# Taking an expert's result out of PSUM behind the third tile of the next expert

### Which function is being tuned?

```python
def _swiglu(h, w_gu, w_down):
    g, u = jnp.split(h @ w_gu, 2, axis=-1)
    return (jax.nn.silu(g) * u) @ w_down

def _moe(h, w_router, b_router, w_gu, w_down):
    ...
    out = jnp.zeros_like(h)
    for e in range(N_EXPERTS):
        out = out + combine[..., e:e + 1] * _swiglu(h, w_gu[e], w_down[e])
    return out
```

### What was edited?

ScalarE's `y_hi(0)` and VectorE's `y_lo(.., 0)` move from the end of an expert's loop body to behind the third tile (i = 2) of the next one; for the last expert they stand behind the loop. The two that stood ahead of the loop are gone: the first expert takes zeros at its own third tile. The eight shares on TensorE move from tiles 0 to 3 and 6 to 9 to tiles 4 to 7 and 10 to 13, the additions from tiles 2 to 5 and 8 to 11 to tiles 7 to 10 and 13 to 16, and taking bank 7 from tile 5 to tile 10. The weights are turned at tile 16 instead of 11 and used at tile 19 instead of 13. The gather goes from the seventh to the fifth down tile, the turning of its result from the ninth to the seventh.

```diff
@@ -813,7 +813,6 @@
             def experts(rnd):
                 B = (NE + 1) * rnd
                 a.wait_ge(s_round_clear, rnd + 1)
-                y_hi(0)
                 gathered(B)
                 gathered_hi(B)
                 with a.Fori(0, NE) as e0:
@@ -825,7 +824,10 @@
                             a.wait_ge(s_tile_done, e * (2 * TILES_E) + (2 * (SPLIT_AT_M + i - SPLIT) + p + 1))
                             a.activation(whi[:, i % SPLIT, c0:c0 + HALF], ring[:, (T_MOE + i) % RING, c0:c0 + HALF], ACT.Copy
                                          ).then_inc(s_split_hi, 1)
-                        if i == 5:
+                        if i == 2:
+                            a.wait_ge(s_tile_done, e * (2 * TILES_E) + 2 * SPLIT_AT_M)
+                            y_hi(0)
+                        if i == 10:
                             a.wait_ge(s_share_done, (e0 + B) * 8 + 4)
                             y_hi(1)
                         if i == 36:
@@ -843,9 +845,8 @@
                             a.wait_ge(s_eact_turned, e * 7 + (j + 1))
                             a.activation(actTh[:, 4 * j:4 * j + 4, :], ps[:, 4 + j % 2, :].rearrange("p (k s) -> p k s", k=4),
                                          ACT.Copy).then_inc(s_eactT_hi, 1)
-                    a.wait_ge(s_tile_done, e * (2 * TILES_E) + 2 * (SPLIT_AT_M + TILES_E))
-                    a.wait_ge(s_scatter_ready, e + 1)
-                    y_hi(0)
+                a.wait_ge(s_tile_done, (NE * rnd + NE) * (2 * TILES_E) + 2 * SPLIT_AT_M)
+                y_hi(0)
                 a.wait_ge(s_share_done, (B + NE) * 8 + 4)
                 y_hi(1)
 
@@ -1409,7 +1410,6 @@
                 v.memset(slotw, 0.0)
                 v.memset(DT[:].bitcast(F32), 0.0).then_inc(s_round_clear, 1)
                 matrices(rnd, 0, base)
-                y_lo(B, 0)
                 gathered_lo(B)
                 with v.Fori(0, NE) as e0:
                     e = e0 + NE * rnd
@@ -1419,13 +1419,15 @@
                             v.wait_ge(s_split_hi, e * (2 * TILES_E) + (2 * (SPLIT_AT_M + i) + p + 1))
                             v.tensor_tensor(wlo[:, i % SPLIT, c0:c0 + HALF], ring[:, (T_MOE + i) % RING, c0:c0 + HALF],
                                             whi[:, i % SPLIT, c0:c0 + HALF].bitcast(F32), ALU.subtract).then_inc(s_lo_ready, 1)
-                        if 2 <= i <= 5:
-                            add_share(e0 + B, i - 2)
-                        if i == 5:
+                        if i == 2:
+                            y_lo(e0 + B, 0)
+                        if 7 <= i <= 10:
+                            add_share(e0 + B, i - 7)
+                        if i == 10:
                             y_lo(e0 + B, 1)
-                        if 8 <= i <= 11:
-                            add_share(e0 + B, i - 4)
-                        if i == 13:
+                        if 13 <= i <= 16:
+                            add_share(e0 + B, i - 9)
+                        if i == 19:
                             v.wait_ge(s_weights_turned, e + 1)
                             v.tensor_scalar(DT[:], ps[:, 7, 0:NTOK], 0.0, None, ALU.is_gt)
                             v.tensor_reduce(slotw, ps[:, 7, 0:NTOK], AX, ALU.add).then_inc(s_scatter_ready, 1)
@@ -1444,7 +1446,7 @@
                             v.wait_ge(s_eactT_hi, e * 7 + (j + 1))
                             v.tensor_tensor(actTl[:, 4 * j:4 * j + 4, :], ps[:, 4 + j % 2, :].rearrange("p (k s) -> p k s", k=4),
                                             actTh[:, 4 * j:4 * j + 4, :].bitcast(F32), ALU.subtract).then_inc(s_eactT_lo, 1)
-                    y_lo(e0 + (B + 1), 0)
+                y_lo(B + NE, 0)
                 for c in range(DC):
                     if c == 4:
                         y_lo(B + NE, 1)
@@ -1989,11 +1991,11 @@
                                 if kc % 2 == 1:
                                     ins.then_inc(s_tile_done, 1)
                                 if kc % 4 == 3:
-                                    if i < 4:
-                                        share(e0 + B, i)
-                                    if 6 <= i < 10:
-                                        share(e0 + B, i - 2)
-                                    if i == 11:
+                                    if 4 <= i < 8:
+                                        share(e0 + B, i - 4)
+                                    if 10 <= i < 14:
+                                        share(e0 + B, i - 6)
+                                    if i == 16:
                                         pe.wait_ge(s_share_added, (e0 + B) * 8 + 8)
                                         for t, (t0, m) in enumerate(TOK):
                                             ins = pe.transpose(ps[:, 7, t0:t0 + m], Dw[0:m, t, :], ident[0:m, 0:m])
@@ -2004,9 +2006,9 @@
                     for i in range(14):
                         if i == 4:
                             turn(6)
+                        if i == 5:
+                            gather(e0 + (B + 1))
                         if i == 7:
-                            gather(e0 + (B + 1))
-                        if i == 9:
                             turn_gathered(e0 + (B + 1))
                         hi = whi[:, (28 + i) % SPLIT, :].rearrange("p (k n) -> p k n", k=2)
                         lo = wlo[:, (28 + i) % SPLIT, :].rearrange("p (k n) -> p k n", k=2)
```

### What does the profiler show before the change?

The page is one execution under the profiler, slowest core; times in us unless marked ns, Lnnn a source line. Parts: engine busy times, 40 slices in busy tenths (PEclk is TensorE's granted clock), DMA queues, the critical chain, the costliest instruction groups (busy, mean ns, idle before and its releaser), DMA issues.

```text
span 2323.2 us, 31307 instructions
## 1 busy us (share of the span) xinstructions
PE 2054.6 (88%) x10715; PEld 1627.2 (70%) x10715; DVE 1523.6 (66%) x2051; ACT 1172.3 (50%) x1333; POOL 14.9 (1%) x26
## 2 busy tenths in 40 slices
PE   5888899869647899989769999999999999999994
PEld 3555533745536899989757878787887878787883
DVE  6656511267422545445649889797988889797984
ACT  4445300124311333333228778686877778686771
POOL 0000000100000000000000000000000000000000
PEclk9999999558878999999979999999999999999996
DMA  9788722200457755434309989898998989898970
GB/s 280 250 282 281 253 73 80 64 0 1 135 166 204 280 174 165 163 128 146 114 34 317 359 301 382 288 367 302 345 354 300 386 288 374 290 357 303 346 301 23
DMA packets 262794, 537.68 MB, mean 231 GB/s; under 512 B 14876, under 2 KB 56068, under 8 KB 262438
## 3 DMA queue, kind: packets, MB, share of 16 engines
q1 hardware_dynamic: 258514, 520.34, 63.6%
q0 software_dynamic: 1984, 13.45, 1.7%
q10 hardware_dynamic: 2196, 2.61, 0.4%
HBM read 533.32 MB, written 11.35 MB: 234 GB/s over the span
## 4 chain that ended last, share of the span: by engine, by line
PE 78%; DVE 7%; SPq 5%; issue 4%; ACT 2%; DMA 2%; POOL 0%; ACTq 0%; DVEq 0%; PEldq 0%; POOLq 0%
PE ps L2021 13%; PE ps L1476 13%; PE ps L1986 9%; PE ps L1988 9%; PE ps L1987 9%; PE ps L1827 5%; PE ps L1829 5%; PE ps L1828 5%; SPq L520 3%; SPq L521 2%; PE ps L1934 1%; PE ps L1707 1%; DVE alo L873 1%; PE ps L1970 1%; DMA ring<-in_w_ada 1%
## 5 line engine op out<-in xcount | busy, mean ns | idle before, releaser
L1420 DVE TENSOR_TENSOR wlo<-ring,whi 128x1024 fp32r<-128x1024 f32 x672 | 787.0, 1218 | 76.7 <-ACT whi L826 60.7
L826 ACT ACTIVATE whi<-ring 128x1024 fp32r<-128x1024 f32 x672 | 695.2, 1059 | 139.1 <-PE ps L1988 111.6
L1986 PE MATMUL ps<-whi,XTh 128*128 128x512 f32 x896 | 362.0, 404 | 35.8 <-DVE wlo L1420 35.8
L1988 PE MATMUL ps<-whi,XTl 128*128 128x512 f32 x896 | 356.1, 397 | 0.0
L1987 PE MATMUL ps<-wlo,XTh 128*128 128x512 f32 x896 | 356.0, 397 | 0.0
L1986 PEld LDWEIGHTS ps<-whi,XTh 128*128 128x128 f32 x896 | 172.6, 193 | 72.1 <-issue 39.1
L1988 PEld LDWEIGHTS ps<-whi,XTl 128*128 128x128 f32 x896 | 172.2, 192 | 38.0
L1987 PEld LDWEIGHTS ps<-wlo,XTh 128*128 128x128 f32 x896 | 173.1, 193 | 32.9
L1238 DVE TENSOR_TENSOR flo<-ring,fhi 128x2048 fp32r<-128x2048 f32 x42 | 96.2, 2291 | 138.0 <-ACT fhi L633 138.0
L633 ACT ACTIVATE fhi<-ring 128x2048 fp32r<-128x2048 f32 x42 | 80.4, 1914 | 174.7 <-PE ps L1829 174.7
L873 DVE TENSOR_TENSOR alo<-ring,ahi 128x2048 fp32r<-128x2048 f32 x48 | 109.4, 2281 | 76.3 <-ACT ahi L626 76.0
(11 more groups left out here) (332 smaller groups left out, 3151.7 us busy)
## 6 DMA issues: line engine op xcount, KB each, us to landing
ring<-in_w_moe_gu SPq DMA_DIRECT2D x224, 1024.0 KB, 6.9
ring<-in_w_moe_down SPq DMA_DIRECT2D x112, 1024.0 KB, 7.5
ring<-in_w_ada SPq DMA_DIRECT2D x48, 1024.0 KB, 8.0
ring<-in_w_ff_gu SPq DMA_DIRECT2D x28, 1024.0 KB, 5.2
ring<-in_cache_cmp_kv SPq DMA_DIRECT2D x128, 128.0 KB, 4.0
ring<-in_cache_sel_kv SPq DMA_DIRECT2D x128, 128.0 KB, 2.1
ring<-in_w_ff_down SPq DMA_DIRECT2D x14, 1024.0 KB, 5.1
ring<-in_w_conv_in SPq DMA_DIRECT2D x12, 1024.0 KB, 5.1
```

Of the source, the lines that this page charges most:

```text
L826: a.activation(whi[:, i % SPLIT, c0:c0 + HALF], ring[:, (T_MOE + i) % RING, c0:c0 + HALF], ACT.Copy).then_inc(s_split_hi, 1)
L1420: v.tensor_tensor(wlo[:, i % SPLIT, c0:c0 + HALF], ring[:, (T_MOE + i) % RING, c0:c0 + HALF], whi[:, i % SPLIT, c0:c0 + HALF].bitcast(F32) ...
L1986: pe.matmul(out, XTh[:, kc, :], hi, start=kc == 0, stop=False)
L1988: ins = pe.matmul(out, XTl[:, kc, :], hi, start=False, stop=kc == 7)
```

### What were the times without the change?

| | us |
|---|---|
| median of 3 runs (2324.63 to 2326.43) | 2325.89 |
| the profiled execution's own time | 2325.1 |
| its span | 2323.2 |
| PE busy, share of the span | 2054.6 (88%) |
| PE weight loads busy | 1627.2 (70%) |
| DVE (VectorE) busy | 1523.6 (66%) |
| ACT (ScalarE) busy | 1172.3 (50%) |
| `wlo` subtraction, one half tile (672 of them) | 1.218 |
| `whi` copy, one half tile (672 of them) | 1.059 |

### Did it help?

Run time went down by 1.7%.

The changed kernel takes 2286.9 us (median of 4 runs, 2285.07 to 2288.55) against 2325.86 us for the kernel before on the same chip: a ratio of 0.9833, 95% interval 0.9816 to 0.985, so 39 us less. The page of the changed kernel begins so; the last row is that of an expert's first weight product (`whi` by `XTh`), with the idle time before it at the end.

The account below looks back on a forecast made before the run. TensorE was taken to set the expert stage's pace, stopping only between experts. Stops of 31 us plus slow clock of 16 make 47, less 5 for short waits, about 42 us gained: 2284 us, range 2272 to 2304.

Parts of the forecast that it names:

- The stops: Between two experts TensorE's first matmul stands 4.48 us idle; seven boundaries make about 31 us, which should all go.
- The slow clock behind them: After each boundary stop matmuls last 0.63 us instead of 0.39 for some 5.5 us; 16 us over seven should go.
- The gather and the prologue: The prologue's two operations leave and the earlier gather saves ScalarE waits that TensorE never feels: counted as nothing.
- DMA: At the boundaries DMA loses about 6.5 us per expert of its 7 us of idle time there.
- The waits that come back: Shares now need VectorE two tiles ahead instead of one; 5 us taken off for short waits.
- The way to the other side: Three shares per expert each wait 2.9 us, 70 us lost, ending at 2349 us; slower by over 0.2%: 0.05.

### Why was the prediction right, but for one term?

The main cause of the measured gain is that TensorE no longer stops between two experts. Before, ScalarE had to wait for the old expert's last product, take one PSUM bank and only then split the next expert's first tile; at each of the seven boundaries TensorE stood 4.48 us idle and then ran its next 7 to 12 matmuls at about half speed, one every 0.43 us instead of every 0.23. With the bank taken behind the split of the third tile both are gone: with this part of the change alone the kernel takes 2282.64 us against 2324.46, and with all the other parts but not this one 2333.27.

- **The stops: forecast 31 us, found 31.4 of idle time.** Seven waits of 4.48 us are in the trace before, none in the one after. From the start of the old expert's last product to that of the new one's first it was 4.87 us at each and is 0.23 now, so seven stops gave back 32.5 us.
- **The slow clock behind them: forecast 16 us, found 16.8.** Before, an expert's first sixteen matmuls took 5.05 and 5.06 us behind two of the seven stops and 5.90 to 6.37 us behind the other five, from the first start to that of the seventeenth. At the fast level they would take 3.45 us: an estimate from the first twelve in the trace after (2.72 us) and the next four in the trace before, behind a stop whose slow stretch was over by then (0.73 us). That makes 1.6 us at two boundaries and 2.4 to 2.9 us at five. After the change the matmuls on both sides of the boundary are alike and the granted clock is 1.00. The Trainium skill's page "TensorE: Matmul & The Clock Gate" (section "Wait — 56ns, not 53.3ns?") gives 426.7 ns from start to start for 512 columns at 1.2 GHz and about 216 ns at 2.4 GHz; the trace agrees for the slow level (0.43 us) and shows 0.227 us for the fast one, where the measurement decides.
- **The gather and the prologue: counted as nothing, and the gather is nothing.** With the gather put back two tiles the kernel takes 2287.01 us, as with it moved. ScalarE's 31 us of waits in seven experts vanish or return without any effect on the time. The prologue's part was not run by itself. Its two operations only moved to the first expert's third tile (ScalarE and VectorE have as many operations as before), and the start of the expert stage does not follow them: its first product came at 1221.59 us before and 1220.65 us after the change, but at 1220.39 us with all of the change except the taking of the bank, where the two stand in the prologue, and at 1222.76 us with only the taking of the bank moved, where they don't.
- **DMA: thought to cost a little, cost nothing.** It had a third of its time free at the boundaries and uses that now (370 GB/s instead of 231 over the first boundary), but no wait of an engine is put down to a transfer in the expert stage (1400 to 2222 us), before or after.
- **The waits that come back: forecast 5 us, found 11. This term missed.** The place was named rightly: the shares, the products that spread an expert's result over the tokens, now need VectorE two tiles ahead instead of one. The size was taken too small, and the prediction spread it over short waits of all kinds. It is one wait per expert: the second share waits 1.04 us for the first addition, since that stands behind the splits of tile i = 7, and these come late behind a table load (1.28 us) and a silu on ScalarE. The table load was not in the sum. With the first four additions one tile earlier, ahead of those splits, the wait is gone and the kernel takes 2275.25 us. Counted by whole experts (126.43 against 125.07 us), the wait cost 1.36 us in each, 10.9 us in eight. That it is the table load which tips it was not run by itself: by an estimate from the rows, 1.28 us earlier the addition would have been done before TensorE was ready for the second share at 1366.28, and the last four shares, whose additions stand around a silu without a load, wait for nothing.
- **The way to the other side: three shares that each wait 2.9 us, and 2349 us in the end.** It was wrong in number and length. One of the three waits, for 1.04 us, and VectorE makes up the rest in the tiles between; it had 19.93 us of 20 in a window in the middle of an expert, but less than that around the shares' new place (18.25).

So the sum was 47 less 5, and by the traces it is 49 (32.5 and 16.8) less 11. With the 0.9 us by which the expert stage began earlier in the second trace that gives 39.3 us, against 38.6 us between the two spans; the last 0.7 us was not traced. That the forecast of 42 us came within 3 of the measured 39 is in part luck: the gain was taken some 2 us too small and the new wait 6 us too small, and the two partly cancel.

The table load deserves a line of its own, as it stood in the old stop as well. ScalarE's and VectorE's rows of the kernel before, right behind the taking of the bank at 1349.18:

```profile
1349.89 1.28 ACT L826 ACT_TABLE_LOAD   x1
1351.18 6.74 ACT L826 ACTIVATE whi<-ring 128x1024 fp32r<-128x1024 f32 x7
```

```profile
1352.27 6.90 DVE L1420 TENSOR_TENSOR wlo<-ring,whi 128x1024 fp32r<-128x1024 f32 x6 [1.61 <-ACT whi L826]
```

So the stop was 0.69 us for taking the bank, 1.28 us for the load, 1.06 us for the first `whi`, 1.22 us for its `wlo`, with hand-overs 4.48 us. The Trainium skill's page "ScalarE: Activation LUTs" (section "What ACT_TABLE_LOAD costs") gives about 1283 ns for the load, which the traces show to the digit (1283 ns for each load in the expert stage), and about 2.66 us with a drain for every switch. Here the operation after a load began 1.31 to 1.32 us after the end of the one before it, and the measurement decides: with 2.66 us the stop would, by estimate, have been near 5.8 us.

### What carries over to other kernels?

When a stage's results leave PSUM, look at what stands behind that copy in the order of the engine that makes it: if the next stage's first operand is made there, the tensor engine waits for copy and operand in a row, and here a copy placed behind three operands, as many as there are buffers, cost the tensor engine no wait. When consumers are moved later to make room, count for each pair how many tiles ahead the other engine must be for its answer, and put the answer before the next split, not behind it; one place in VectorE's order was worth 11 us here. And move alone what carries the gain first: here the other moves were worth nothing, or cost time.

### What did the runs show of the hardware?

A stop of 1.04 us leaves TensorE's clock alone: the matmuls right behind it last 0.39 to 0.40 us, as before it, and the window around it has a granted clock of 1.00. In the kernel before, each stop of 4.48 us was followed by matmuls at the slow level (0.63 us each, a granted clock of 0.50). How long the slow level then lasted was not the same for seven equal stops in one run: 7 slow matmuls at two boundaries, 11 or 12 at the others.

Nor does the slow level always begin with the first matmul. With every part of the change except the taking of the bank, the stops are the same 4.48 us, but at three of the seven boundaries the first three matmuls still ran at or near the fast level (0.39 to 0.49 us), and the slow stretch came behind them:

```profile
1487.26 0.49 PE L1986 MATMUL ps<-whi,XTh 128*128 128x512 f32 x1 [4.48 <-DVE wlo L1420]
1487.59 0.40 PE L1987 MATMUL ps<-wlo,XTh 128*128 128x512 f32 x1
...
1488.40 0.63 PE L1987 MATMUL ps<-wlo,XTh 128*128 128x512 f32 x1
```

Whoever reads only the first few matmuls behind a stop can thus miss the slow stretch.

A short stop costs more than its idle time. The 1.04 us wait of the second share moved its start by 1.20 us, the next share's by another 0.11 us, and the whole expert by 1.36 us. The first 0.16 us of this is the same behind the long stops: 4.48 us of idle time were 4.64 us from start to start.
